# Attention by head pairs with P as the stationary operand, and the projections of three of four pairs moved between its scores

## The edit

- Attention goes by pairs of heads. The projections of K, Q and V are done for one pair at a time: 128 columns of each weight. Only those of the first pair stay ahead of attention. A unit of V is four runs of 128 columns per input slice instead of one of 512.
- The other 60 units and 14 of the first 16 units of gate logits are cut in quarters of two input slices each, and a quarter stands between the scores and the weighted sum of a group (pairs 0 to 2 for K, Q and V; pair 3 for the gates). VectorE evicts the K, Q and V units, and ScalarE takes a tanh of the gate units into a stash.
- The weighted sum has PT as the stationary operand, 128x128 at a time, and 65 columns of V with the ones moving. y comes with queries on partitions, so the reciprocal is of 4 values per partition; y is turned back by a matmul with the identity. The trips to DRAM for row sums are gone, as are the copies of K and Q per head.
- Scores run one group ahead in two slots of PSUM, not two in three.
- The gating unit's projections, Gelus and mixing stand in one list with the normalization and the first pair's projections; ScalarE evicts all of them.
- x comes in half chunks through five buffers. The sigmoid is 0.5 (1 + tanh(z/2)), with the 0.5 in the output projection's eviction.

```diff
-def stage1_units(pos):
+def stage1_order():
+    o = [("sq", 0, 0), ("sq", 0, 1), ("n", 0)]
+    o += [("k", 0), ("v", 0), ("q", 0), ("f", 0), ("sq", 1, 0), ("sq", 1, 1), ("n", 1)]
+    o += [("k", 1), ("v", 1), ("f", 1), ("u", 0), ("u", 1), ("sq", 2, 0), ("sq", 2, 1), ("u", 2), ("n", 2), ("u", 3)]
...
+def filler_units():
     units = []
+    for p in range(1, NP):
+        for I in range(4):
+            units += [("k", p, I), ("v", p, I), ("k", p, 4 + I), ("v", p, 4 + I), ("q", p, 4 + I)]
+    for dc in range(2):
+        for I in range(4):
+            units += [("ga", dc, I), ("gb", dc, I)]
     return units
...
+    for k in range(3 * per_pair):
+        quarter_at[k] = (k // 4, k % 4)
...
+            def project(bank, kind, wt, ch, kcs, first_pos=None):
+                for kc in kcs:
...
+                    if kind == "v":
+                        for b in range(4):
+                            ins = e.matmul(pss[:, bank * 512 + b * 128:bank * 512 + (b + 1) * 128], hch(ch, kc, b * 128, 128), wt[:, kc * 128:(kc + 1) * 128], ...)
+                    else:
+                        ins = e.matmul(ps(bank), wt[:, kc * 128:(kc + 1) * 128], hch(ch, kc), start=kc == 0, stop=kc == 7)
...
             def scores(k):
-                sb = 2 * (k % 3)
+                sb = 2 * (k % 2)
...
             def weighted(k):
...
                 for i, j in enumerate(blks):
-                    ins = e.matmul(pss[0:rows, yb * 512 + c0:(yb + 1) * 512], vslab(j, h), PT[k % 3][:, i * 512 + c0:(i + 1) * 512],
-                                   start=first and i == 0, stop=last and i == 1)
+                    for d in range(c0 // 128, 4):
+                        ins = e.matmul(pss[:, yb + d * 65:yb + (d + 1) * 65], PT[k % 3][:, i * 512 + d * 128:i * 512 + (d + 1) * 128],
+                                       V[p % 2][:, j * 130 + hd * 65:j * 130 + (hd + 1) * 65], start=first and n == 0, stop=last and i == 1, ...)
+                        n += 1
...
             scores(0)
-            scores(1)
             for k in range(G):
-                if k + 2 < G:
-                    scores(k + 2)
+                if k + 1 < G:
+                    scores(k + 1)
+                if k in quarter_at:
+                    u, qr = quarter_at[k]
+                    filler(u, [qr])
                 weighted(k)
+                if k in turn_at:
+                    turn(turn_at[k])
...
             for k in range(G):
-                    e.tensor_copy(ysb[r % 2][0:rows, :], pss[0:rows, (6 + r % 2) * 512:(7 + r % 2) * 512]).then_inc(v_y, 1)
-                for r in norm_at.get(k, []):
-                    normalize(r)
+                u, qr = quarter_at.get(k, (NPROJ, 0))
+                if u < NPROJ and qr == 3:
+                    evict_filler(u)
+                if k in ylast:
+                    w.wait_ge(p_pv, k + 1)
+                    normalize(ylast[k])
+                if k in turn_at:
+                    take_turn(turn_at[k])
```

More of the change, by code:

```diff
@@ L14 @@
 NH = 8
+NP = 4
 EPS = 1e-6
@@ L21 @@
 OFF_P = 0
[L22 to L32, removed]
+OFF_B = 9 * KB
+OFF_HP = 19 * KB
+OFF_HO = 51 * KB
+OFF_C0 = 83 * KB
+OFF_U = 115 * KB + 512
+OFF_YA = 131 * KB + 512
+OFF_C1 = 147 * KB + 512
+OFF_W = 180 * KB
+OFF_YN = 192 * KB
+OFF_PT = 200 * KB
 ARENA = 207 * KB + 512
@@ L68, in attention_groups @@
 def attention_groups():
     groups = []
-    for h in range(NH):
+    for p in range(NP):
         for I in range(4):
[L73 to L77, removed]
@@ L78, in attention_groups @@
-    return groups
+            for e in range(2):
+                full = list(range(0, 4 * I)) + list(range(16, 16 + 4 * I))
+                gl = [((full[i], full[i + 1]), 0, False) for i in range(0, len(full), 2)]
+                gl += [((4 * I + d, 16 + 4 * I + d), d * 128, True) for d in range(4)]
+                for gi, (blks, c0, diag) in enumerate(gl):
+                    groups.append((p, I, e, blks, c0, diag, gi == 0, gi == len(gl) - 1))
+    return groups
+def filler_units():
+    units = []
+    for p in range(1, NP):
[4 more added lines that the diff above has]
+            units += [("ga", dc, I), ("gb", dc, I)]
+    return units
@@ L102, in build @@
     out_d = nc.dram_tensor("out", [4, 128, 8 * 512], F32, kind="ExternalOutput").ap()
-    scr_d = nc.dram_tensor("scr", [32, 512], F32, kind="Internal").ap()
     scrk_d = nc.dram_tensor("scrk", [NH * NAUG, 4096], BF16, kind="Internal").ap()
     scrq_d = nc.dram_tensor("scrq", [NH * NAUG, T], BF16, kind="Internal").ap()
+    stage1 = stage1_order()
+    unit_no = {}
+    for item in stage1:
+        if item[0] in "kvqus":
+            unit_no[item] = len(unit_no)
+    NU = len(unit_no)
+    last_in_bank = {2 + n % 4: n for n in range(NU)}
+    unit_bank = lambda item: 2 + unit_no[item] % 4
     groups = attention_groups()
     G = len(groups)
[L109 to L119, removed]
+    per_pair = G // NP
+    fillers = filler_units()
+    NPROJ = 60
+    NG_SLOT = 14
+    quarter_at = {}
+    for k in range(3 * per_pair):
+        quarter_at[k] = (k // 4, k % 4)
+    for s in range(per_pair):
+        a, b = s * 4 * NG_SLOT // per_pair, (s + 1) * 4 * NG_SLOT // per_pair
+        if b > a:
+            quarter_at[3 * per_pair + s] = (NPROJ + a // 4, a % 4)
+    turn_at = {}
+    for k in range(G):
+        if groups[k][7] and groups[k][2] == 1:
+            turn_at[k + 3] = 4 * groups[k][0] + groups[k][1]
+    ylast = {}
+    for k in range(G):
+        if groups[k][7]:
+            ylast[k] = len(ylast)
     fin4_order = [(1, 0), (0, 4), (0, 0), (1, 1), (0, 5), (0, 1), (1, 2), (0, 6), (0, 2), (1, 3), (0, 7), (0, 3)]
-    kq_list = [(pos, b, kind) for pos in range(8) for kind, b in stage1_units(pos) if kind in "kq"]
-    kq_place = {u: i for i, u in enumerate(kq_list)}
     NF = 32
@@ L166, in build @@
[L166 to L175, removed]
@@ new lines, in build @@
+        hown = at("hown", 8 * T, BF16, OFF_HO)
+        uT = at("uT", 4 * T, BF16, OFF_U)
+        yaT = at("yaT", 4 * T, BF16, OFF_YA)
+        OFFC = [OFF_C0, OFF_C1]
+        KA = [at("KA%d" % i, 4096, BF16, OFFC[i]) for i in range(2)]
+        KBt = [at("KB%d" % i, 4096, BF16, OFFC[i] + 8 * KB) for i in range(2)]
+        QA = [at("QA%d" % i, T, BF16, OFFC[i] + 16 * KB) for i in range(2)]
+        QB = [at("QB%d" % i, T, BF16, OFFC[i] + 20 * KB) for i in range(2)]
+        V = [at("V%d" % i, 32 * 130, BF16, OFFC[i] + 24 * KB) for i in range(2)]
@@ L179, in build @@
+        sq = at("sq", 8 * 512, BF16, OFF_C1 + 24 * KB)
+        g32 = [at("g32_%d" % i, 512, F32, OFF_YN + 2 * KB * i) for i in range(4)]
+        stmp = [at("stmp%d" % i, 512, F32, OFF_PT + 2 * KB * (i + 1)) for i in range(2)]
+        vln = [at("vln%d" % i, 512, BF16, OFF_PT + i * KB) for i in range(2)]
+        bexp = at("bexp", 256, F32, OFF_PT + 6 * KB)
+        fo = OFF_C1
         AK = at("AK", 32 * 48, BF16, fo)
@@ L193, in build @@
[L193 to L201, removed]
@@ L227, in build @@
         mvv = mv16[:, :].rearrange("p (b c) -> p b c", c=2)
+        V4 = [V[i][:, :].rearrange("p (b e d) -> p b e d", e=2, d=65) for i in range(2)]
         g1 = lambda kc: gains[:, kc:kc + 1]
@@ L343, in sv_unit, with f_unit @@
+            def f_unit(pos):
+                w.wait_ge(d_wf, 16)
+                for b in range(4):
+                    c0 = 512 + (chunk(pos) * 4 + b) * 8
+                    for kc in range(8):
+                        w.wait_ge(v_h, 8 * pos + kc + 1)
+                        ins = e.matmul(pss[:, c0:c0 + 8], hch(chunk(pos), kc, b * 128, 128), wf[:, kc * 8:(kc + 1) * 8], start=kc == 0, stop=kc == 7)
+                ins.then_inc(p_f, 1)
+            def sv_unit(bank, blk):
                 w.wait_ge(d_WSV, 16)
@@ L360, in u_unit, with bias @@
-                ins.then_inc(p_u, 1)
+                    w.wait_ge(v_h, 16 * I + kc + 1)
+                    ins = e.matmul(ps(bank), WU[:, kc * 512 + cc * 128:kc * 512 + (cc + 1) * 128], hch(4 + I, kc), start=kc == 0, stop=kc == 7)
+                ins.then_inc(p_unit, 1)
+            def bias():
+                w.wait_ge(d_wsTb, 16)
+                w.wait_ge(v_ws, 1)
+                for g in range(8):
+                    pr, gp = g // 2, g % 2
+                    ins = e.matmul(pss[gp * 64:(gp + 1) * 64, 3584 + pr * 128:3584 + (pr + 1) * 128], onesb[:, 0:64], wsTb[:, g * 128:(g + 1) * 128], start=True, stop=True)
+                ins.then_inc(p_bias, 1)
@@ L427, in _ @@
-            for b in range(12, 16):
-                mix(b)
-            def scores(k):
-                h, I, blks, c0, diag, first, last = groups[k]
-                sb = 2 * (k % 3)
-                w.wait_ge(d_ind[h % 2], 32)
-                w.wait_ge(d_head[h % 2], 64 * (h // 2 + 1))
-                if k >= 3:
-                    w.wait_ge(a_e, k - 2)
-                elif k == 0:
-                    w.wait_ge(a_gel, 16)
-                elif k == 1:
-                    w.wait_ge(a_u, 16)
+            for item in stage1:
```

(212 more changed lines are left out.)

792 lines of the change are left out of this document (316 added, 476 removed).

## The program it belongs to

```python
h = rmsnorm(x, norm1_g[l])
p = h @ w_in[l]
q, k, v, f_logit, u, sv, gates = jnp.split(p, splits, axis=-1)
logf = jax.nn.log_sigmoid(f_logit + b_f[l])
y_a = forgetting_attention(q, k, v, logf).reshape(bsz, seq, 512) @ w_a[l]
    # logit[t,s] = q_t.k_s/8 + sum_{s<j<=t} logf[j], s <= t; softmax; @ v
y_b = spatial_gating(gelu(u), gelu(sv), ...) @ w_b[l]   # u * (W_s LN(sv) + b)
g_a, g_b = jnp.split(gates, 2, axis=-1)
merged = sigmoid(g_a) * y_a + sigmoid(g_b) * y_b
x = x + merged @ w_o[l]
x = x + square(relu(rmsnorm(x, norm2_g[l]) @ w_up[l])) @ w_down[l]
return rmsnorm(x, normf_g)
```

## Baseline

| | us |
|---|---|
| time, median of 3 runs | 1269.88 (1269.56 to 1270.09) |
| the profiled execution's own time | 1268.1 |
| span of the profiled core (the slowest) | 1266.5 |
| busy in that span: TensorE / VectorE / ScalarE / GpSimd | 1186.8 / 556.7 / 535.7 / 224.1 |
| exponentials on ScalarE, both lines | 208.8 + 53.3 |
| reciprocals on VectorE, 32 of them | 107.1 |

### One profiled run, no edit

One profiled execution on the slowest core, in us unless ns is written; L12 is line 12 of the kernel. 1 busy time (PEld: TensorE's weight loads), 2 busy tenths in 40 slices (PEclk: granted clock), 3 DMA queues, 4 the chain that ended last, 5 costly groups with the idle time before them and its releaser, 6 DMA issues.

```text
span 1266.5 us, 18104 instructions; the slowest of 8 cores (1260.7 to 1266.5 us)
## 1 busy us (share of the span) xinstructions
PE 1186.8 (94%) x5964; PEld 537.7 (42%) x5964; DVE 556.7 (44%) x722; ACT 535.7 (42%) x781; POOL 224.1 (18%) x225
## 2 busy tenths in 40 slices
PE   2899999969999999979999989999999999999994
PEld 0344444434444444434444434444444444444441
DVE  1243436644655555542222246534334433433456
ACT  3245333459999999952222234211111111112253
POOL 1000002340000000002222200332333233233220
PEclk8899999979999999989999999999999999999997
DMA  9632230104111111023312073303032130303025
GB/s 215 185 101 100 75 60 14 40 7 90 46 45 45 41 45 45 18 68 63 67 37 47 5 169 106 68 1 67 3 65 43 25 68 1 67 4 63 1 76 191
DMA packets 22841, 78.35 MB, mean 62 GB/s; under 512 B 4032, under 2 KB 4896, under 8 KB 17168
## 3 DMA queue, kind: packets, MB, share of 16 engines
q0 software_dynamic: 5312, 31.18, 14.5%
q1 hardware_dynamic: 17152, 45.99, 12.1%
q10 hardware_dynamic: 288, 0.03, 0.0%
HBM read 93.03 MB, written 9.04 MB: 81 GB/s over the span
## 4 chain that ended last, share of the span: by engine, by line
PE 87%; DMA 5%; DVE 3%; issue 2%; ACT 1%; POOL 1%; DVEq 0%; ACTq 0%; POOLq 0%; SPq 0%
PE pss L550 17%; PE pss L567 17%; PE pss L465 11%; PE pss L447 9%; PE pss L318 7%; PE pss L492 4%; PE pss L295 4%; PE pss L497 4%; PE pss L534 3%; DMA WQ<-wproj 3%; PE pss L508 2%; PE pss L502 2%; PE pss L358 2%; PE pss L519 1%; DMA xres<-xown 1%
## 5 line engine op out<-in xcount | busy, mean ns | idle before, releaser
L927 DVE TENSOR_TENSOR x1T<-pss,x1T 128x512 f32<-128x512 f32 x256 | 176.0, 690 | 249.4 <-PE pss L567 225.1
L567 PE MATMUL pss<-aT,fdn 128*128 128x512 bf16 x1024 | 226.9, 379 | 0.8 <-DVE x1T L927 0.8
L550 PE MATMUL pss<-h2T,fup 128*128 128x512 bf16 x1024 | 226.2, 379 | 1.1 <-DVE x1T L914 1.1
L723 ACT ACTIVATE rl<-pss 128x512 f32<-128x512 f32 x128 | 76.3, 597 | 334.7 <-PE pss L550 331.9
L688 ACT ACTIVATE PT<-pss 128x1024 bf16<-128x1024 f32 x224 | 208.8, 1063 | 14.7 <-PE pss L447 11.2
L465 PE MATMUL pss<-PT,VP 128*65 128x512 bf16 (+7 forms) x640 | 170.4, 347 | 10.7 <-ACT PT L688 9.6
L1001 POOL TENSOR_TENSOR aT<-rl 128x512 bf16<-128x512 f32 x128 | 133.7, 1046 | 260.6 <-ACT rl L723 260.6
L447 PE MATMUL pss<-QpT,KpT 86*128 86x512 bf16 (+3 forms) x640 | 171.1, 350 | 0.0
L567 PEld LDWEIGHTS pss<-aT,fdn 128*128 128x128 bf16 x1024 | 100.1, 98 | 122.4 <-issue 2.3
L550 PEld LDWEIGHTS pss<-h2T,fup 128*128 128x128 bf16 x1024 | 100.3, 98 | 122.0 <-issue 1.6
L868 DVE RECIPROCAL rec<-rec 64x512 f32<-64x512 f32 x32 | 107.1, 3347 | 73.0 <-DMA rec<-scr 72.8
(11 more groups left out here) (126 smaller groups left out, 1046.0 us busy)
## 6 DMA issues: line engine op xcount, KB each, us to landing
xbuf<-xown SPq DMA_DIRECT2D x8, 1024.0 KB, 6.1
xbuf<-xprev SPq DMA_DIRECT2D x8, 1024.0 KB, 5.1
xres<-xown SPq DMA_DIRECT2D x32, 256.0 KB, 4.2
fup<-w_up POOLq DMA_DIRECT2D x8, 1024.0 KB, 10.6
fdn<-w_down POOLq DMA_DIRECT2D x8, 1024.0 KB, 15.0
out<-ostg SPq DMA_DIRECT2D x32, 256.0 KB, 2.1
Wb<-wmrg POOLq DMA_DIRECT2D x8, 768.0 KB, 8.3
KpT<-KT SPq DMA_DIRECT2D x8, 512.0 KB
```

The costliest lines, as they stand in the source:

```text
L550: ins = e.matmul(ps(fc), fup[e8 % 2][:, kc * 512 + fc * 128:kc * 512 + (fc + 1) * 128], h2T[:, kc * T + I * 512:kc * T + (I + 1) * 512], s ...
L567: ins = e.matmul(ps(4 + dc % 4), fdn[e8 % 2][:, fc * 1024 + dc * 128:fc * 1024 + (dc + 1) * 128], aT[n % 2][:, fc * 512:(fc + 1) * 512], s ...
L927: e.tensor_tensor(xsl(dc, I), ps(4 + dc % 4), xsl(dc, I), ALU.add).then_inc(v_dn, 1)
```

## Measured

Faster: a run takes 1.2% less time than it did.

The changed kernel takes 1255.18 us (median of 4 runs, 1253.67 to 1256.02) against 1269.99 us: the ratio is 0.9882 with a 95% interval of 0.9865 to 0.9899. It is faster by 15 us where 97 were forecast.

| us | before | after |
|---|---|---|
| first scores start | 279.6 | 200.4 |
| from there to the merge | 275.2 | 359.0 |
| from there to the output projection | 174.9 | 154.1 |
| output projection starts | 729.7 | 713.5 |

A forecast was written before the change was run, and what follows sets the result against it. Attention, paced by ScalarE before, was to be bound by TensorE (329 us above ScalarE's 270). First part minus 118, attention plus 51, merge minus 28, the rest unchanged: minus 95, giving 1,173 us, range 1,140 to 1,212.

The forecast's parts named there:

- stages of 160, 340 and 140 us: Forecast stage times: first part 160 us for 278, attention 340 for 289, merge 168 minus 28.
- the price of a P block: Attention's weighted sum: a P block with 65 columns takes about 32 ns, 2,176 of them 70 us instead of 116.
- its strongest rival: Weighted sum: each P block costs its unhidden 98 ns weight load, 213 us not 70, time about 1,317; slower: chance 0.05.
- I take 160 us for 278: First part, before attention: 117 us of ScalarE work beside 123 of TensorE work takes 160 us, minus 118.
- some 14 us shorter: Start of the first part: with a third of the weights to wait for, it shortens by some 14 us.
- now above ScalarE's 270 ... with stalls at its two ends 340: Attention: 329 us of TensorE work exceeds ScalarE's 270; with end stalls 340 instead of 289, plus 51.
- The 289 us that the forecast started from: Attention before the change: 278 us and 11 more until the merge starts.
- 329 forecast: Attention's TensorE work: scores and mask 128, weighted sums 70, projections 104, gates 24, turns 3 us.
- minus 28: Merge: it loses 16 gate units and pays two back, minus 28 of its 168 us.

## Review

### Why the prediction was right in direction and more than six times too large

**The main cause.** The change takes about 47 us of work from TensorE and adds about 31 us in which it waits or runs at half clock (a granted clock of 0.5); the difference of 16, less 1.5 us lost behind it, is the 15 us measured. At full-clock paces the work ahead of the output projection was 633 us and is 586: the weighted sums went from 116 to 66, and turning y back costs 3. The time beyond that work was 55 us in the first part, 33 in attention and 9 in the merge; it is 80, 36 and 12. The prediction's stages of 160, 340 and 140 us leave about 54 us for these losses, down from 97; they rose to 128.

**Right: the price of a P block.** The prediction put a 128x128 block of P (the exponentials, now the weights) with 65 columns of V at 32 ns, from forget-logit matmuls that start 26 ns apart, and named as its strongest rival that each would cost the listed 98 ns of its weight load. The starts after the change are 30 ns apart; the rival falls. The Trainium skill says in "TensorE: Matmul & The Clock Gate", section "Wait — 56ns, not 53.3ns?", that matmuls at full clock start N/2.4 GHz plus 2.5 ns apart, an estimate of 29.6 ns for 65 columns; this trace agrees.

**Wrong: the step "I take 160 us for 278" (the first part).** It took 200.4. The sum of the work was right, 121 us; what was wrong is that the time lost beside it would shrink, from 55 us to under 40. It rose by 25: by an estimate from the starts of the matmuls, 11 us of this are matmuls of first K units that come only as fast as VectorE makes the pieces of h, 0.65 us apart where 0.22 would do, 9 are longer waits and 4 work at half pace. Before the change TensorE was busy for 164.7 of the 165 us from 40 to 205. So the reading that fits is that the 60 projection units that left had been the cover under which each chunk's squares, norm, Ln, Exp and h were made, and under which 2 MB of x per chunk arrived. With the gating unit put behind the projections, so that nothing covers a chunk but its own few units, the kernel took 1283.72 us and the first scores came at 228.7: the gating unit between the chunks is worth 28 us, without which the change would have lost. (Most of the 28 showed as waits inside the gating unit, whose mixes waited 24 us in place of 6, so each covers the other.) Even so there is not enough cover at the two ends. In the first 73 us TensorE has 30 us of work while 229 GB/s arrive; in the last 51 it has 26. The start, which was to get some 14 us shorter with fewer weights to wait for, got longer: in its first 73 us the kernel before had done some 38 us of work (an estimate by the same paces) where this one did 30. The waits for weights went, 9 us, and the chunk's own chain took their place.

How much of this is on the path the runs show in part. With the squares taken ahead of ScalarE's evictions the time fell by 6 us, and then the squares waited for x; with 2 MB less to load on top, the first scores came 3 us earlier again. With TensorE kept busy by needless matmuls the granted clock of the first 73 us went from 0.86 to 1.00 and the time fell by 7 us: the half clock costs something of its own, but the waits that bring it cost more. Four staging tiles in place of two, for the decay rows on their way to DRAM, changed nothing (1253.63 us). Nothing points to ScalarE's load, 112 us of 200, as the limit: with the gating unit behind the projections there were 11 table loads instead of 17 and the part got longer, though more than the load was changed there. A first unit that does not follow the pieces of h was not tried. What fixes the last 50 us stays open, and so does what would remove the larger part of the 80.

**Too small: "now above ScalarE's 270 ... with stalls at its two ends 340" (attention).** It took 359 for 323 us of work, 84 us more than before where 51 were forecast. Two steps failed. The 289 us that the forecast started from reached to 567 us, but the merge's first matmuls start at 554.1, and a wait of 6.5 us for the last y stands among them:

```profile
554.07 1.89 PE L492 MATMUL pss<-hown,Wb 128*128 128x512 bf16 x8
...
565.01 1.86 PE L508 MATMUL pss<-QT,Wb 128*128 128x512 bf16 x4 [6.47 <-DVE QT L870]
```

So attention had taken 275. And the loss: the sum of the work held (329 forecast; its 121 for scores should be 117, as the weighted sum has the same columns, which stands on both sides), but the loss of 33 us before, of which the forecast left 11, came back as 36. Some 21 of the 36 lie in the last pair, which took 93.7 us for some 73 us of TensorE work. The rest shows as waits for exponentials (14 us in the whole stage) and a wait of 3.5 us for the first eviction into the second pair's K, with half clock around it; VectorE stood idle for 10 us ahead of that eviction, until a transfer of constant rows (QB<-qind) had landed. With all gate units put back into the merge the last pair fell to 82.2 us, the merge grew by 13, and the time was 1257.01 us, so those units had brought about 2 us in all, no more than the noise. How the waits for exponentials divide between the two slots of PSUM in place of three and the order of the list was not tried.

**Too large: "minus 28" for the merge.** It gained 21. The sum itself was off: 16 gate units less the two paid back are 14, 24 us at the prediction's own price. The other 3 are lost time. The shorter first two slabs met a queue with 4 MB of the output projection's weights ahead: an 8.6 us wait for the third slab. With those weights loaded later the wait was 3.8 us and the kernel took 1249.87 us. The kernel before had lost time there too, the 6.5 us for the last y, so the merge's loss grew by only 3.

### What to carry to other kernels

Before moving work off a stage, ask what that work was covering: busy units between a chunk's steps hide its chain and its transfers, and when they go the stage keeps its waits, not its work. Work at the new place counts only as far as it fills idle time there, so forecast the lost time of each stage (its length less its work at full clock) beside the work, and read it from starts, since listed busy time can hold waits. Where a stage gets shorter, look again at every prefetch timed by its old length.

### What the runs showed of the hardware

- Matmuls whose 128x128 weights change every time start 26 ns apart with 8 columns and 30 ns apart with 65; the listed 98 ns of a weight load is hidden.
- The same exponential of 128x1024 took 0.93 us of ScalarE's time when ScalarE paced the stage (208.8 us for 224, the groups nearly back to back) and 1.01 us when scores paced it (226.5 us for 224). The Trainium skill says in "ScalarE: Activation LUTs", section "What ACT_TABLE_LOAD costs", that activations issued back to back overlap by about 93 ns; the 0.08 us between the two traces agrees.
- Matmuls that are fed piece by piece can list as busy without a gap: at half clock eight of 512 columns list 5.22 us in one run, though they start 0.65 us apart, behind VectorE's pieces of h; with the clock at 1.00 the same ones still start 0.66 us apart, and the waits show.
- Needless matmuls in the waits raised the granted clock of the first 73 us from 0.86 to 1.00 and shortened the kernel by 7 us, though they took TensorE's time.
